# A hybrid decoder layer on one core: router transposes taken from the residual rows, ranks and slot table made tile by tile

## The chip, the cores and the metric

The kernel runs on one core of a Trainium2 chip. The metric is the device time of one execution in microseconds (us), the median of several runs.

## The reference

One layer of a decoder in float32, for 512 prompt tokens and 8 sample tokens, 1,024 wide. A mixer (two recurrent head groups and an output projection) is added to the residual x, and then a two-level mixture of experts:

```
x = x + mixer(rmsnorm(x))
xn = rmsnorm(x)
p_group = softmax(xn @ wg + bg);  group = argmax            # 4 groups
top-2 of 8 logits (xn @ we + be) inside that group          # 32 experts in all
y = x + sum over the 2 experts of w * ((silu(xn @ w1) * (xn @ w3)) @ w2)
out = rmsnorm(y)
```

An expert has w1 and w3 of 1,024 x 256 and w2 of 256 x 1,024, 3.1 MB together. All 32 are loaded in each execution, some 100 MB.

## The kernel before, in words

The program is written out engine by engine; on each engine instructions run in the order of the code, and engines wait for one another through semaphores. Nothing is planned by a scheduler.

Token rows are cut into five tiles, taken in the order of `TILE_ORDER`: tile 0 (128 rows), the tile of the 8 sample rows, then tiles 1, 2 and 3. This text calls them the first to the fifth tile. The mixer ends with the **output products**: `out_rows(i, half)` makes half of a tile's 1,024 output columns from the mixed rows `GY` and the weights `WC` (L1551; the short tile's products are L1399). VectorE adds them to the residual rows `X` (`residual`, L1245, for the short tile four chained adds a half, L1249).

The **router** works tile by tile beside the products. ScalarE sums squares of `X`, takes the root (L793, L795), VectorE inverts it (`invert_root`, L892), ScalarE scales the rows into `XS` (L797). TensorE transposes `XS` (L1374), VectorE copies the transposes with the gain into `XNT` (`evac_xt`, L887), TensorE makes the 36 logits (L1590), VectorE adds the bias (L1262) and runs `route`: some 17 small operations that choose the group and the two experts, make one-hots `OH` and token codes `OHV`, and add up the counts `CHO` and `CUM` (L1237). All tiles done, two products with a triangular and a full matrix of ones make every token's position at its expert (L1606), VectorE makes `RANK` from it (L1277), the number of rounds `NRND` (one round serves 64 tokens of each expert; here one is enough), ten slot one-hots `PM` (L1311), and 20 products of these with `OHV` (L1671) give the **slot table**: which token row stands in which of an expert's 64 slots. VectorE turns it into integers `DSTI` and `SRCI` (L1313, L1316).

SyncE's queue writes the scaled rows `XS` to DRAM (`xn_rows`), and after the fifth tile's it loads experts 2 and 3 (L439; experts 0 and 1 are loaded before the output products end). The **expert loop** takes experts in 16 pairs. GpSimd gathers a pair's 128 token rows from `xn_rows` by an indirect DMA (L624, L597), copying the index column first (L621, L594). TensorE transposes them (`turn`, L1617), VectorE copies with the gain (`xgt`, L1289), then the up products (`up`, L1629), the gate (L810, L1294), its transposes (L1639), and the down products (`down`, L1653), which GpSimd scatters to `expert_rows` (L609). Weights stand in four slots; SyncE loads the next w1 and w3 into a slot when its up product is done, ScalarE the next w2. A fifth place keeps one late expert's weights; it is loaded once the first two gathers have landed.

After the loop VectorE combines the expert rows with the residual (L1349) and the last norm follows.

## Time and profile before

| | us |
|---|---|
| median of 3 runs (627.41 to 628.8) | 628.06 |
| the profiled execution | 629.99 |
| its span, first to last instruction | 628.2 |
| PE (TensorE) busy in the span | 510.6 |
| DVE (VectorE) busy | 229.5 |
| ACT (ScalarE) busy | 142.6 |
| POOL (GpSimd) busy | 80.3 |

The DMA queues moved 144.62 MB, a mean of 230 GB/s over the span.

How to read the rows further down. A row of a timeline has start and duration in us, engine, line of the kernel, operation, output<-input by the program's names (buffer numbers left out) with shapes, and xcount for merged rows; in brackets the idle time of the engine ahead of it and what ended it. A `T` or `Vt` is a large buffer in which smaller ones lie: the gathered rows lie in `T`, the router's small tensors in `Vt`, the first experts' weights in `SLOT`. PE counts two records for a float32 product. POOL is GpSimd, SPq the DMA issues of SyncE. A row of the windows view has the stretch, its length, busy us of PE, PE's weight loads, DVE, ACT and POOL with instruction counts, the granted share of TensorE's clock (1.00 is 2.4 GHz, 0.50 is 1.2 GHz), the busy share of the 16 DMA engines, and GB/s.

### The profile page before, as it was taken

The page shows a single profiled execution, that of the slowest core. Times are in us where ns is not written, and L with a number is a line of the kernel's source. Part 1 is how long each engine was busy: PE and PEld are TensorE (multiplying, and loading weights), DVE is VectorE, ACT ScalarE, POOL GpSimd, SP SyncE. Part 2 cuts the span into 40 slices and gives each one's busy share as a digit, 9 for nine tenths or more (in the row PEclk, how much of TensorE's full clock was granted, in tenths as well). Part 3 has the DMA queues.
Part 4 walks back from the last instruction along what each step waited for, and adds up shares of the span by engine and source line. Part 5 has one row for each costly group of instructions (what it writes and reads, how often), then busy time and mean ns, then how long its engine had stood idle before and what let it go on. Part 6 is the DMA issues. An engine that isn't in the chain of part 4 may idle for free. (4 is left out here: it accounts for less than half of the span.)

```text
span 628.2 us, 6560 instructions
## 1 busy us (share of the span) xinstructions
PE 510.6 (81%) x2320; PEld 297.2 (47%) x2320; DVE 229.5 (37%) x519; ACT 142.6 (23%) x267; POOL 80.3 (13%) x129
## 2 busy tenths in 40 slices
PE   2899999999999997999945995959595959689700
PEld 2788888546888863454533332323232323223200
DVE  1274112295779757523373111111111111011157
ACT  6310124640343644221110010101000000001233
POOL 4000000010022111100002011111111110201114
PEclk9899999999999997999955996979697989979955
DMA  8503030313046152910095899999999999958363
GB/s 275 194 2 135 0 135 0 135 37 136 0 137 206 31 186 67 390 59 28 26 365 202 360 417 421 402 423 415 422 407 421 403 425 416 421 218 362 120 277 136
DMA packets 33150, 144.62 MB, mean 230 GB/s; under 512 B 6489, under 2 KB 6661, under 8 KB 20320
## 3 DMA queue, kind: packets, MB, share of 16 engines
q1 hardware_dynamic: 22264, 100.57, 40.8%
q10 hardware_dynamic: 3888, 28.31, 10.9%
q0 software_dynamic: 6976, 15.44, 7.4%
q8 instruction: 14, 0.23, 0.2%
q14 instruction: 8, 0.07, 0.0%
HBM read 137.49 MB, written 15.10 MB: 243 GB/s over the span
## 5 line engine op out<-in xcount | busy, mean ns | idle before, releaser
L1390 PE MATMUL ps<-XNT,WC 128*128 128x260 f32 x640 | 144.9, 386 | 1.2 <-PE ps L1390 0.6
L1390 PEld LDWEIGHTS ps<-XNT,WC 128*128 128x128 f32 x640 | 121.8, 192 | 23.4 <-issue 4.0
L1629 PE MATMUL ps<-WC,XRC 128*64 128x512 f32 x128 | 65.5, 671 | 2.2 <-DMA GY<-in_exp_w 2.2
L1629 PE MATMUL ps<-GY,XRC 128*64 128x512 f32 x128 | 65.5, 671 | 0.0
L1617 PE MATMUL ps<-IDENT,T 128*128 128x128 f32 x128 | 24.3, 351 | 47.6 <-DMA T<-xn_rows,GIDX 46.3
L1551 PE MATMUL ps<-WC,GY 128*128 128x512 f32 x128 | 58.7, 611 | 1.0 <-DVE GY L1184 0.5
L1629 PE MATMUL ps<-SLOT,XRC 128*64 128x512 f32 x240 | 57.7, 605 | 0.8 <-DMA SLOT<-in_exp_w 0.8
L1294 DVE TENSOR_TENSOR XRC<-ps,XRC 128x256 f32<-128x256 f32 x16 | 6.8, 424 | 113.0 <-ACT XRC L810 113.0
L810 ACT ACTIVATE XRC<-ps 128x256 f32<-128x256 f32 x16 | 6.1, 383 | 176.9 <-PE ps L1629 176.9
L1289 DVE TENSOR_TENSOR XRC<-ps,G 128x512 f32<-128x512 f32 x32 | 20.6, 686 | 64.5 <-PE ps L1617 64.5
L1617 PEld LDWEIGHTS ps<-IDENT,T 128*128 128x128 f32 x128 | 20.4, 207 | 49.4 <-issue 47.5
L609 POOL DMA_INDIRECT expert_rows<-T,SIDX x16 | 16.1, 1008 | 205.1 <-ACT T L824 192.1
L1629 PEld LDWEIGHTS ps<-WC,XRC 128*64 128x64 f32 x128 | 19.1, 156 | 42.8 <-issue 42.6
L1551 PEld LDWEIGHTS ps<-WC,GY 128*128 128x128 f32 x128 | 24.4, 196 | 29.5 <-issue 28.3
L1629 PEld LDWEIGHTS ps<-SLOT,XRC 128*64 128x64 f32 x240 | 17.8, 139 | 34.8 <-issue 33.1
L1653 PE MATMUL ps<-WC,XRC 128*64 128x512 f32 x128 | 28.9, 593 | 0.6 <-ACT XRC L814 0.6
L1653 PE MATMUL ps<-SLOT,XRC 128*64 128x512 f32 x120 | 28.8, 592 | 0.0
L1439 PE MATMUL ps<-WC,XNT 128*128 128x512 f32 x64 | 28.2, 596 | 0.3 <-DVE Vt L1022 0.3
L1299 DVE COPY T<-ps 128x512 f32<-128x512 f32 x16 | 11.1, 691 | 44.3 <-PE ps L1653 44.3
L1374 PE MATMUL ps<-IDENT,XS 128*128 128x128 f32 (+1 forms) x80 | 13.6, 320 | 13.5 <-ACT XS L669 13.4
L824 ACT ACTIVATE T<-ps 128x512 f32<-128x512 f32 x16 | 9.6, 597 | 64.5 <-issue 50.1
L1374 PEld LDWEIGHTS ps<-IDENT,XS 128*128 128x128 f32 (+1 forms) x80 | 11.7, 202 | 17.5 <-issue 10.0
(273 smaller groups left out, 594.9 us busy)
## 6 DMA issues: line engine op xcount, KB each, us to landing
SLOT<-in_exp_w SPq DMA_DIRECT2D x32, 1024.0 KB, 18.2
WC<-in_exp_w SPq DMA_DIRECT2D x18, 1024.0 KB, 7.9
GY<-in_exp_w SPq DMA_DIRECT2D x16, 1024.0 KB, 16.5
WC<-in_exp_w ACTq DMA_DIRECT2D x14, 1024.0 KB, 10.3
SLOT<-in_exp_w ACTq DMA_DIRECT2D x13, 1024.0 KB, 10.1
WC<-in_w_in SPq DMA_DIRECT2D x6, 2048.0 KB, 9.2
WC<-in_w_out SPq DMA_DIRECT2D x2, 2048.0 KB, 7.6
X<-in_x_prompt SPq DMA_DIRECT2D x4, 512.0 KB, 5.3
```

What stands on the lines that cost most here:

```text
L609: pool.indirect_dma_start(out=ye_dram, out_offset=bass.IndirectOffsetOnAxis(ap=SIDX[:, p, :].bitcast(U32), axis=0), in_=YO[p], in_offset=None,
L824: act.activation(YO[p][:, 0:512], PS[5][:, :], ACT.Copy).then_inc(s_ya, 1)
L1289: dve.tensor_tensor(XGT[p][:, 4 * j:4 * j + 4, :], PS[j][:, :].rearrange("p (k t) -> p k t", k=4), bc(G2[:, 4 * j:4 * j + 4], 2, P), ALU.m ...
L1294: dve.tensor_tensor(HG[p], PS[2 + p][:, FE:2 * FE], HS[p], ALU.mult).then_inc(s_hg, 1)
L1299: dve.tensor_copy(YO[p][:, 512:1024], PS[6][:, :]).then_inc(s_yd, 1)
L1374: ins = pe.transpose(ps[:, k * P:k * P + n], xv[:, 4 * j + k, :], IDENT[0:n, 0:n])
L1390: ins = pe.matmul(ps[:, 0:HALF], WC[:, j % 2, k, m * P:(m + 1) * P], XNT[:, k, hf * HALF:(hf + 1) * HALF], start=(k == 0), stop=(k == KD - 1))
L1439: ins = pe.matmul(ps[:, :], XNT[:, k, c * P:(c + 1) * P], WC[:, 1, k, :], start=(k == 0), stop=(k == KD - 1))
L1551: ins = pe.matmul(ps[:, :], rows, weights, start=(j == 0), stop=(j == 2 * NH - 1), skip_group_check=True)
L1617: ins = pe.transpose(PS[k // 4][:, (k % 4) * P:(k % 4 + 1) * P], xv[:, k, :], IDENT[:])
L1629: ins = pe.matmul(PS[2 + p][at:at + CAP, :], XGT[p][:, k, at:at + CAP], weights[two][0][:, :, k, :], start=(k == 0), stop=(k == KD - 1), t ...
L1653: ins = pe.matmul(PS[5 + half][at:at + CAP, :], HT[p][:, j, at:at + CAP], weights[two][1][:, j, half * 512:(half + 1) * 512], start=(j == ...
```

## The change

The router's transposes are taken from the residual rows `X` and no longer from the scaled rows `XS`; the factor 1/rms is multiplied in when the logits leave PSUM, together with the bias. `XS` is still made and written to DRAM, since the experts gather from it. The logits of a tile follow one product half after its transposes. Positions, ranks, slot one-hots and the piece of the slot table are made for each tile instead of once for all. The route has fewer operations (the padded group logits are compared in place, indices are used as integers, token codes are multiplied from the one-hots after the count). The first three gathers take their index column straight from `SRCI`. In the loop's start the first up product stands ahead of the second pair's transposes, and each up product waits for the copied transposes in two halves. One-hots and table for a next round are made at the end of a round.

```
+    for i in range(NT):
+        r += [("x2t", i, 0), ("x2t", i, 1), ("lg", i), ("pos", i)]
...
-                    pool.tensor_copy(GIDX[:, q, :], SRCI[:, q:q + 1]).then_inc(s_gi, 1)
-                    pool.wait_ge(s_gi, base + q + 1)
-                    pool.sem_inc(s_turn, 1)
-                    pool.indirect_dma_start(out=XG[q], out_offset=None, in_=xn_dram,
-                                            in_offset=bass.IndirectOffsetOnAxis(ap=GIDX[:, q, :].bitcast(U32), axis=0),
-                                            bounds_check=TOK - 1, oob_is_err=False).then_inc(s_xg[q], 16)
-                gather(base + 2, slice(2, 3), 0)
+                    fetch(q, SRCI[:, q:q + 1])
+                pool.wait_ge(s_tw, base + 1)
+                pool.sem_inc(s_turn, 1)
+                fetch(0, SRCI[:, 2:3])
...
-                rstep(dve.tensor_copy(EIX[:, c, :], TIX[:, c, 0:2]))
-                dve.tensor_tensor(WK[:, 1, c:c + 1], TOP[:, c, 1:2], TOP[:, c, 0:1], ALU.subtract).then_inc(s_rexp, 1)
                 for k in range(2):
-                    dve.tensor_scalar(OH[:, k, c, :], iota_e, EIX[:, c, k:k + 1], None, ALU.is_equal).then_inc(s_r, 1)
-                    dve.tensor_scalar(OHV[:, k, c, :], iota_e, EIX[:, c, k:k + 1], token_code[:, k, tile:tile + 1],
-                                      ALU.is_equal, ALU.mult).then_inc(s_r, 1)
-                rt[0] += 4
+                    dve.tensor_scalar(OH[:, k, c, :], iota_e, TIX[:, c, k:k + 1], None, ALU.is_equal).then_inc(s_r, 1)
+                rt[0] += 2
                 dve.wait_ge(s_r, rt[0])
                 rstep(dve.tensor_tensor(CHO[:, c, :], OH[:, 0, c, :], OH[:, 1, c, :], ALU.add))
                 n = ROWS[tile]
                 if n < P:
                     rstep(dve.tensor_copy(CUM[:, c + 1, :], CUM[:, c, :]))
-                rstep(dve.tensor_tensor(CUM[0:n, c + 1, :], CUM[0:n, c, :], CHO[0:n, c, :], ALU.add))
+                dve.tensor_tensor(CUM[0:n, c + 1, :], CUM[0:n, c, :], CHO[0:n, c, :], ALU.add).then_inc(s_oh, 1)
+                dve.tensor_tensor(WK[:, 1, c:c + 1], TOP[:, c, 1:2], TOP[:, c, 0:1], ALU.subtract).then_inc(s_rexp, 1)
+                for k in range(2):
+                    dve.tensor_scalar(OHV[:, k, c, :], OH[:, k, c, :], token_code[:, k, tile:tile + 1], None,
+                                      ALU.mult).then_inc(s_ohv, 1)
+                dve.wait_ge(s_oh, c + 1)
+
+            def rank(c):
+                ps = await_ps(dve, ("pos", c))
+                dve.wait_ge(s_ohv, 2 * c + 2)
+                rstep(dve.tensor_tensor(OH[:, :, c, :], OH[:, :, c, :], bc(ps[:, 0:NE], 1, 2), ALU.mult))
+                rstep(dve.reduce_sum(RANK[:, :, c], OH[:, :, c, :], AX_X))
+                dve.tensor_tensor(PM[:, c], bc(iota_s, 1, 2), bc(RANK[:, :, c], 2, CAP), ALU.is_equal).then_inc(s_pm, 1)
...
-            for i in range(NT + 2):
+            for i in range(NT + 1):
                 if i < NT:
                     residual(i, 0)
-                if i > 1:
-                    ps = await_ps(dve, ("lg", i - 2))
-                    n = ROWS[TILE_ORDER[i - 2]]
-                    read(dve.tensor_tensor(LG[0:n, i - 2, :], ps[0:n, 0:GROUPS + NE], RB[0:n, :], ALU.add), ("lg", i - 2))
+                if i > 0:
+                    c = TILE_ORDER[i - 1]
+                    n = ROWS[c]
+                    evac_xt("x2t", i - 1, G2, c)
+                    invert_root(NT + i - 1, c)
+                    dve.wait_ge(s_rstd, NT + i)
+                    ps = await_ps(dve, ("lg", i - 1))
+                    read(dve.scalar_tensor_tensor(out=LG[0:n, i - 1, :], in0=ps[0:n, 0:NL], scalar=RSTD[0:n, c:c + 1],
+                                                  in1=RB[0:n, :], op0=ALU.mult, op1=ALU.add), ("lg", i - 1))
+                    await_read(dve, ("lg", i - 1))
+                    route(i - 1, c)
                 if i < NT:
                     residual(i, 1)
-                if 1 <= i <= NT:
-                    evac_xt("x2t", i - 1, G2, TILE_ORDER[i - 1])
-                if i < NT:
-                    invert_root(NT + i, TILE_ORDER[i])
-                if i > 1:
-                    await_read(dve, ("lg", i - 2))
-                    route(i - 2, TILE_ORDER[i - 2])
-            dve.sem_inc(s_oh, 1)
-
-
-            ps = await_ps(dve, ("pos",))
-            pos = ps[:, 0:NT * NE].rearrange("p (i e) -> p i e", i=NT)
-            rstep(dve.tensor_tensor(OH[:], OH[:], bc(pos, 1, 2), ALU.mult))
-            rstep(dve.reduce_sum(RANK[:], OH[:], AX_X))
-            rstep(dve.reduce_max(CNT[:, 0:1], ps[:, NT * NE:(NT + 1) * NE], AX_X))
+                if 0 < i < NT:
+                    rank(i - 1)
+            rank(NT - 1)
...
+            def row_tables(r):
+                dve.wait_ge(s_tab, r + 1)
+                dve.tensor_scalar(DSTI[:, 0:NPAIR], PS[B_T][:, 0:NPAIR], float(BIG), None, ALU.add).then_inc(s_tabs, 1)
+                dve.wait_ge(s_tabs, r + 1)
+                dve.tensor_scalar(SRCI[:, 0:NPAIR], DSTI[:, 0:NPAIR], 1, None, ALU.arith_shift_right).then_inc(s_tabr, 1)
+
+            row_tables(0)
...
-                dve.wait_ge(s_rdone, r + 1)
-                for j in range(2 * NT):
-                    i, k = j // 2, j % 2
-                    dve.wait_ge(s_pmu, r * (2 * NT) + max(j - NPM + 1, 0) + 1)
-                    dve.tensor_scalar(PM[:, j % NPM, :], iota_s, RANK[:, k, i:i + 1], None, ALU.is_equal).then_inc(s_pm, 1)
...
+            def turn_rows(i):
+                c = TILE_ORDER[i]
+                pe.wait_ge(s_opr, 2 * i + 2)
+                transpose_rows("x2t", i, c, X[0:ROWS[c], c, :])
...
+            def positions(i):
+                ps = claim(pe, ("pos", i))
+                pe.wait_ge(s_oh, i + 1)
+                wide = 2 if i == NT - 1 else 1
+                for lhs, src, first in ((LTRI, CHO, True), (ONES, CUM, False)):
+                    ins = pe.matmul(ps[:, 0:wide * NE], lhs[:], src[:, i:i + wide, :].rearrange("p i e -> p (i e)"),
+                                    start=first, stop=not first)
+                written(ins, ("pos", i))
...
+            def slot_table(i):
+                n = ROWS[TILE_ORDER[i]]
+                for k in range(2):
+                    by_pair = OHV[0:n, k, i, :].rearrange("p (q two) -> p q two", two=2)
+                    for two in range(2):
+                        at = two * CAP
+                        ins = pe.matmul(PS[B_T][at:at + CAP, 0:NPAIR], PM[0:n, i, k, :], by_pair[:, :, two],
+                                        start=(i == 0 and k == 0), stop=(i == NT - 1 and k == 1), tile_position=(0, at),
+                                        skip_group_check=True)
+                return ins
+
+            def slot_table_of(i):
+                pe.wait_ge(s_ohv, 2 * i + 2)
+                pe.wait_ge(s_pm, i + 1)
+                return slot_table(i)
+
+            for i in range(1, NT):
+                out_rows(i, 0)
                 if i > 1:
-                    c = TILE_ORDER[i - 2]
-                    n = ROWS[c]
-                    ps = claim(pe, ("lg", i - 2))
-                    await_read(pe, ("x2t", i - 2, 1))
-                    for k in range(KD):
-                        ins = pe.matmul(ps[0:n, 0:GROUPS + NE], XNT[:, k, c * P:c * P + n], WR[:, k, :],
-                                        start=(k == 0), stop=(k == KD - 1))
-                    written(ins, ("lg", i - 2))
-                if 0 < i < NT:
+                    slot_table_of(i - 2)
+                turn_rows(i - 1)
+                if TILE_ORDER[i] < CH:
+                    out_rows(i, 1, part=(0, 2))
+                    logits(i - 1)
+                    out_rows(i, 1, part=(2, 2 * NH))
+                else:
                     out_rows(i, 1)
-                if 1 <= i <= NT:
-                    pe.wait_ge(s_xs, NT + i)
-                    transpose_rows("x2t", i - 1, TILE_ORDER[i - 1])
-                    bank, use = ROT[("x2t", i - 1, 1)]
-                    pe.wait_ge(s_written[bank], use + 1)
-                    pe.sem_inc(s_xst, 1)
-
-
-            ps = claim(pe, ("pos",))
-            pe.wait_ge(s_oh, 1)
-            for lhs, src, first in ((LTRI, CHO, True), (ONES, CUM, False)):
-                ins = pe.matmul(ps[:, 0:(NT + 1) * NE], lhs[:], src[:, :, :].rearrange("p i e -> p (i e)"), start=first, stop=not first)
-            written(ins, ("pos",))
+                    logits(i - 1)
+                positions(i - 1)
+            turn_rows(NT - 1)
+            slot_table_of(NT - 2)
+            logits(NT - 1)
+            positions(NT - 1)
+            slot_table_of(NT - 1).then_inc(s_tab, 1)
...
                 turn(base, 0, half_n)
+                up(base, 0, r, 0)
                 turn(base + 1, 1, half_n)
-                up(base, 0, r, 0)
                 turn_h(base, 0)
...
+                pe.wait_ge(s_pm, NT + r + 1)
+                for i in range(NT):
+                    ins = slot_table(i)
+                ins.then_inc(s_tab, 1)
```

On TensorE, from the short tile's products (8x512) to the third tile's: before,

```order
L1399 MATMUL ps6<-WC,GY 8x512 [waits y_normed,states_ready]
L1399 MATMUL ps6<-WC,GY 8x512 x7
L1399 MATMUL ps7<-WC,GY 8x512 [waits y_normed,states_ready]
L1399 MATMUL ps7<-WC,GY 8x512 x7
L1374 MATMUL ps1<-IDENT,XS 128x128 [waits rot_read1,rows_scaled]
L1374 MATMUL ps1<-IDENT,XS 128x128 x3
L1374 MATMUL ps2<-IDENT,XS 128x128 [waits rot_read2]
L1374 MATMUL ps2<-IDENT,XS 128x128 x3
L1551 MATMUL ps4<-WC,GY 128x512 [waits rot_written2,out_product_read]
```

and after, from inside the first tile's transposes (L1384), which stand behind the short tile's first half; L1409 is its second half, L1604 the logits, L1614 the positions and L1561 the third tile's products:

```order
L1384 MATMUL ps1<-IDENT,X 128x128 x3
L1384 MATMUL ps2<-IDENT,X 128x128 [waits rot_read2]
L1384 MATMUL ps2<-IDENT,X 128x128 x3
L1409 MATMUL ps7<-WC,GY 8x512 [waits y_normed,states_ready]
L1409 MATMUL ps7<-WC,GY 8x512 x7
L1604 MATMUL ps0<-WR,XNT 128x40 [waits rot_read1,rot_read0]
L1604 MATMUL ps0<-WR,XNT 128x40 x3
L1604 MATMUL ps0<-WR,XNT 128x40 [waits rot_read2]
L1604 MATMUL ps0<-WR,XNT 128x40 x3
L1614 MATMUL ps1<-Vt,LTRI 128x32 [waits chosen_counted,rot_read1]
L1614 MATMUL ps1<-Vt,ONES 128x32
L1561 MATMUL ps4<-WC,GY 128x512 [waits out_product_read]
```

The first tile's logits and positions moved ahead of the third tile's products, and the positions wait for VectorE's count of that tile (`chosen_counted`).

On TensorE, behind the last output product: before,

```order
L1551 MATMUL ps5<-WC,GY 128x512 x8
L1374 MATMUL ps1<-IDENT,XS 128x128 [waits rot_read1,rows_scaled]
L1374 MATMUL ps1<-IDENT,XS 128x128 x3
L1374 MATMUL ps2<-IDENT,XS 128x128 [waits rot_read2]
L1374 MATMUL ps2<-IDENT,XS 128x128 x3
L1590 MATMUL ps0<-WR,XNT 128x36 [waits rot_written2,rot_read2,rot_read0]
L1590 MATMUL ps0<-WR,XNT 128x36 x7
```

and after, where L1625 are table products:

```order
L1561 MATMUL ps5<-WC,GY 128x512 x6
L1614 MATMUL ps1<-Vt,LTRI 128x32 [waits chosen_counted,rot_read1]
L1614 MATMUL ps1<-Vt,ONES 128x32
L1384 MATMUL ps2<-IDENT,X 128x128 [waits rot_read2,out_product_read]
L1384 MATMUL ps2<-IDENT,X 128x128 x3
L1384 MATMUL ps0<-IDENT,X 128x128 [waits rot_read0]
L1384 MATMUL ps0<-IDENT,X 128x128 x3
L1625 MATMUL ps3<-Vt,T 64x16 [waits slot_onehots_ready,codes_ready]
L1625 MATMUL ps3<-Vt,T 64x16 x3
L1604 MATMUL ps1<-WR,XNT 128x40 [waits rot_read2,rot_read1]
L1604 MATMUL ps1<-WR,XNT 128x40 x3
L1604 MATMUL ps1<-WR,XNT 128x40 [waits rot_read0]
```

In front of both stand the last output products. Before, the fourth tile's transposes and logits stood behind them and the fifth tile's followed; after, only the fifth tile's do, between the fourth tile's positions and its piece of the table.

## Rows read from the trace of the kernel before

**Rows 1.** Windows view, before and in the expert loop; columns as named above.
```profile
331.00:355.00 24.00, 16.22 (x98) 9.09 (x98) 5.34 (x15) 0.84 (x3) 5.15 (x9) 0.69 0.64 237
355.00:549.00 194.00, 152.38 (x691) 59.14 (x688) 28.30 (x48) 15.05 (x36) 29.42 (x48) 0.89 1.01 416
```

**Rows 2.** Timeline of PE, output products with router work between them.
```profile
256.92 3.62 PE L1399 MATMUL ps<-WC,GY 128*8 128x512 f32 x32
260.66 1.16 PE L1374 MATMUL ps<-IDENT,XS 128*128 128x128 f32 x8
261.97 7.11 PE L1551 MATMUL ps<-WC,GY 128*128 128x512 f32 x16
268.92 1.87 PE L1590 MATMUL ps<-WR,XNT 128*128 128x36 f32 x16
...
310.27 1.05 PE L1374 MATMUL ps<-IDENT,XS 128*128 128x128 f32 x8
```

**Rows 3.** Timeline of DVE, short tile's adds, copies, bias, end of the count.
```profile
259.35 5.70 DVE L1249 TENSOR_TENSOR X<-ps,X 8x512 f32<-8x512 f32 x8
265.07 1.29 DVE L887 TENSOR_TENSOR XNT<-ps,G 128x512 f32<-128x512 f32 x2
...
321.54 0.20 DVE L1262 TENSOR_TENSOR Vt<-ps,RB 128x36 f32<-128x36 f32 x1 [0.45 <-PE ps L1590]
...
325.07 0.19 DVE L1237 TENSOR_TENSOR Vt<-Vt 128x32 f32<-128x32 f32 x1
```

**Rows 4.** Timeline of PE at a pause, and the windows view behind it.
```profile
238.71 1.05 PE L1504 MATMUL ps<-XS,QS 128*32 128x512 f32 x4 [1.97 <-DVE XS L1108]
...
240.00:247.00 7.00, 6.14 (x12) 2.78 (x11) 4.30 (x11) 4.03 (x7) 0.36 (x1) 0.51 0.16 48
```

**Rows 5.** Timelines of DVE and SP, from the last add to the loads.
```profile
310.47 0.69 DVE L1245 TENSOR_TENSOR X<-ps,X 128x512 f32<-128x512 f32 x1 [6.75 <-PE ps L1551]
...
312.70 0.16 DVE L892 RECIPROCAL RSTD<-RSTD 128x1 f32<-128x1 f32 x1 [0.35 <-ACT RSTD L795]
...
314.92 1.27 SPq L439 DMA_DIRECT2D WC<-in_exp_w  x2
```

**Rows 6.** Timelines of DVE, PE and POOL, from positions to the first transposes.
```profile
327.12 0.49 DVE L1277 TENSOR_TENSOR Vt<-Vt,ps 128x320 f32<-128x320 f32 x1 [1.86 <-PE ps L1606]
...
330.19 2.32 DVE L1311 TENSOR_SCALAR Vt<-IOF,RANK 128x64 f32<-128x64 f32 x10 [1.46 <-POOLq L588]
330.50 2.56 PE L1671 MATMUL ps<-Vt 128*64 128x16 f32 x40 [3.42 <-DVE Vt L1311]
...
333.40 0.17 DVE L1316 TENSOR_SCALAR SRCI<-DSTI 128x16 int32<-128x16 int32 x1
...
334.89 1.12 POOL L624 DMA_INDIRECT T<-xn_rows,GIDX  x1 [0.96 <-POOL GIDX L621]
...
338.48 1.96 PE L1617 MATMUL ps<-IDENT,T 128*128 128x128 f32 x8 [5.42 <-DMA T<-xn_rows,GIDX]
```

**Rows 7.** Landing times: first gathers, loop's, one at 341.65, last early expert load.
```profile
DMA to landing us min/median/max: 3.5/3.9/4.3
...
DMA to landing us min/median/max: 7.6/13.2/14.6
...
T<-xn_rows,GIDX POOLq DMA_INDIRECT x1, 8.9
...
WC<-in_exp_w SPq DMA_DIRECT2D x1, 1024.0 KB, 17.9
```

**Rows 8.** Timelines of DVE, PE and SP, first expert product and loads behind it.
```profile
340.49 1.29 DVE L1289 TENSOR_TENSOR XRC<-ps,G 128x512 f32<-128x512 f32 x2 [6.92 <-PE ps L1617]
...
343.73 8.11 PE L1629 MATMUL ps<-SLOT,XRC 128*64 128x512 f32 x32
...
352.46 2.18 SPq L439 DMA_DIRECT2D SLOT<-in_exp_w  x4
```

**Rows 9.** Timeline of DVE behind the expert loop.
```profile
602.74 3.92 DVE L1349 SCALAR_TENSOR_TENSOR X<-XNT,WK,X 128x1024 f32<-128x1024 f32 x3 [7.81 <-DMA XNT<-expert_rows]
```

More of the change, by code:

```diff
@@ L44 @@
 KEPT = NE - 3
-NPM = 4
+PAD = 8
+NL = PAD + NE
 NR = 3
@@ L586, in _, with fetch, gather @@
             pool.wait_ge(s_xn[1], 16 * 2)
+            pool.sem_inc(s_rdone, 1)
             pool.wait_ge(s_rnd, 1)
             rounds = pool.value_load(NRND[0:1, 0:1], min_val=1, max_val=MAX_ROUNDS)
-            def gather(n, q, p):
+            def fetch(p, index):
+                pool.indirect_dma_start(out=XG[p], out_offset=None, in_=xn_dram,
+                                        in_offset=bass.IndirectOffsetOnAxis(ap=index.bitcast(U32), axis=0),
+                                        bounds_check=TOK - 1, oob_is_err=False).then_inc(s_xg[p], 16)
+            def gather(n, q, p, copies):
                 pool.wait_ge(s_tw, n - 1)
@@ L1548, in out_rows @@
                 if c < CH:
-                    for j in range(2 * NH) if part is None else range(NH * part, NH * (part + 1)):
+                    for j in range(2 * NH) if part is None else range(*part):
                         rows, weights = products[j]
@@ L1560, in _ @@
             pe.wait_ge(s_sc, 4 * NH)
-            out_rows(0, 0, part=0)
+            out_rows(0, 0, part=(0, NH))
             head_o(NH - 1)
@@ L1569, in _ @@
             chunk(7)
-            out_rows(0, 1, part=0)
+            out_rows(0, 1, part=(0, NH))
             ps = claim(pe, ("htail",))
@@ new lines, in logits @@
+            def logits(i):
+                c = TILE_ORDER[i]
+                n = ROWS[c]
+                ps = claim(pe, ("lg", i))
+                for k in range(KD):
+                    if k % 4 == 0:
+                        await_read(pe, ("x2t", i, k // 4))
+                    ins = pe.matmul(ps[0:n, 0:NL], XNT[:, k, c * P:c * P + n], WR[:, k, :],
+                                    start=(k == 0), stop=(k == KD - 1))
+                written(ins, ("lg", i))
+            def positions(i):
[6 more added lines that the diff above has]
+                written(ins, ("pos", i))
```

109 lines of the change are left out of this document (44 added, 65 removed).

## The prediction

> **What bounds the kernel now.** I read the page's slices first: from about 355 us on the DMA digits stand at 9 without a break while TensorE shows gaps. The windows view puts numbers on it [rows 1]: from 355 to 549 us the DMA engines are busy 1.01 of the time at 416 GB/s, and TensorE only 152 of 194 us. The expert loop is bound by the bytes of the expert weights. In the 24 us ahead of it, 331 to 355, the DMA share is 0.64: 24 x 0.36 = **8.6 us in which the DMA engines stand idle** although bytes are still to come. So two dates decide the end: when the loads of experts 2 and 3 are issued (from there on the DMA engines could be busy to the end of the loop) and how much idle time remains behind that.
>
> Then the timeline, engine by engine, from the last mixer product to the first expert product. TensorE runs the output products back to back, with transposes (1.16 us) and logits (1.87 us) between them, until 310.27 [rows 2]. VectorE adds the last rows at 310.47, SyncE issues experts 2 and 3 from 314.92 [rows 5]. Router work goes on alone until the slot numbers stand (333.40), the first gather is issued at 334.89, and its transposes start at 338.48 [rows 6]. The first expert product starts at 343.73; when it is done SyncE frees two slots and streams, from 352.46 [rows 8].
>
> **Part by part.** *A. The new wait behind the first tile.* The second tile in order is the one of 8 sample rows: its two products take 3.62 us together [rows 2], while VectorE needs 5.70 us for its eight chained adds, 0.71 each [rows 3]. After the change TensorE has, in this order, half of those products (256.92 to 258.7), the first tile's transposes (to 260.0), the other half (261.9), the first tile's logits and its positions, and only then the third tile's products. VectorE does four adds from 258.8 (2.85 us, to 261.6), copies the transposes (two copies, 1.29 us, [rows 3]) and ends at 262.9; the first half of the logits can start at 262.3. They end near 264.0. The positions wait for the route. Before, from the row that adds the bias (321.54) to the end of the count (325.07 + 0.19) is 3.7 us [rows 3]; the change drops a copy and two casts from it and moves three small operations behind it, six operations of about 0.19 us like the two in these rows, 1.1 us in all, leaving 2.6 to 2.7. So the count is there at 266.8. TensorE stands still 0.5 + 2.9 = **3.4 us**, with all later output products queued behind the wait. Bounds: 2 (half the logits overlap better) and 4.5 (semaphore hops). In the later rounds the product halves of 7 us hide the same chain.
>
> *B. Work moved ahead of the last product.* The fourth tile's transposes (1.2) and logits (1.7) now stand ahead of it. Positions for three tiles: two products of 32 columns, 4 records, like a logits record of 1.87 / 16 = 0.12 us [rows 2], so 0.45 each, 1.3. Three pieces of the slot table: 8 records each; the 40 of before took 2.56 us, 0.064 each, at the lower clock [rows 6], so between 0.26 and 0.51 each; I take 0.35, 1.0 in all. Sum **5.2 us**.
>
> The Trainium skill (TensorE: Matmul & The Clock Gate, the section "Wait — 56ns, not 53.3ns?") says that products issued back to back never start less than about 25 ns apart however few columns they have. No row here shows table products at full clock; by that figure, as an estimate, the three pieces would cost 24 x 0.025 = 0.6 us, and the forecast would be 0.4 us lower.
>
> *C. The clock.* The rows show what a pause does: TensorE stood idle 1.97 us before 238.71, with little work around it, and from 240 to 247 us it was granted 0.51, the lower level of 1.2 GHz, though it was busy 6.14 of 7 us [rows 4]. The pause of part A is longer. If some 6.8 us at half speed follow it as well, they fall on the third tile's products and cost up to 3.4 us. I take **2.7**, since part of the low stretch may lie on the pause itself; bounds 0 and 3.4.
>
> *D. From the last product to the loads.* Before, the last add starts at 310.47, the reciprocal at 312.70, the loads at 314.92 [rows 5]. After, the reciprocal stands behind the fourth tile's rank step (0.8, three short operations) and the two copies (1.29): + **0.6 us**. SyncE's queue is unchanged: it still writes the last normed rows before it loads. ScalarE no longer waits for transposes; it waited for the adds anyway. So the loads are issued at 3.4 + 5.2 + 2.7 + 0.6 = **11.9 us later**, 326.8.
>
> *E. From the last add to the first gather.* Before, 334.89 - 310.47 = 24.4 us. After: add 0.7, rank step 0.8, copies 1.3, second half of the logits 1.0, bias 0.2, route to the count 2.4, positions 1.2 (before 1.86 for 192 columns), last rank step 0.8, round count 0.6, GpSimd's reading of it 1.46 (the idle time before the first slot one-hot), 0.96 ahead of an indirect DMA, gaps 0.3: 11.7 us [rows 6]. Only one table piece of five is left behind the last rank, and it and the slot numbers lie beside the round count. The last add is 11.9 - 0.6 = 11.3 later, at 321.8, so the first gather is issued at **333.5** instead of 334.89. Of the index copies two are dropped (0.2 each).
>
> *F. The landing.* Before, the first gathers found the DMA engines nearly empty: 3.5 us; in the loop they take 13.2 in the median; the one issued beside the kept expert's load took 8.9 [rows 7]. Before, the last of the loads of experts 2 and 3 landed 17.9 us behind its issue [rows 7], so after the change they are still moving until about 345, right over both gathers. I take 8.9: 342.4, against 338.4 before. Transposes 1.96 and half a copy 0.7 later (the first product no longer stands behind the second pair's transposes; before it started 3.2 us behind the first copy, 340.49 [rows 8]), it starts at 345.2: **+1.5 us**.
>
> *G. What that makes of the end.* By bytes: loads 11.9 later, at most 8.6 us of idle time removed: **+3.3 us**. By the first product: +1.5. The later of the two holds, because the stream of the loop queues behind the same engines. Nothing in the loop is changed but its index counts. The one-hots, table products and slot numbers for a next round, now at the end of each round (about 3 us), lie under the scatter and the 7.8 us that VectorE waits for expert rows before 602.74 [rows 9]; without that cover they would cost 3.
>
> **The sum** against the profiled execution's own time: 629.99 + 3.3 = 633.3. That execution is 1.9 above the median of 628.06, so the median becomes 631.4; I write 631.3.
>
> **Rivals.** *1. The clock stays up, or the pause is shorter.* 11.9 - 2.7 - 8.6 = +0.6, 628.7: no change. For it: a logits-and-transposes mix elsewhere kept its clock. Against: a shorter pause did lower it [rows 4]. The Trainium skill's advice (same page, "Why this matters for your kernels") warns of long gaps between bursts of matmuls; by its measure the pause of part A would just pass, and this rival would hold. 0.22.
>
> *2. Faster: the gathers, not the bytes, set the loop.* In the loop TensorE's long waits end on gathers, not on weights. If the first gather lands 3.5 us after issue in spite of the loads, at 337.0, the first product starts at 339.8, 3.9 us earlier, and if all that follows moves with it: 624.1. It decides where a gather lands less than 7.4 us behind its issue. Against: 8.9 in the nearest row, and DMA 1.01 busy. The Trainium skill (DMA: Bandwidth & Descriptors, "Queues, rings and completion order") says that each DMA engine takes turns between queues packet by packet, by which a gather beside a full queue should about double, as an estimate from the 3.5 us to 7.0 us, just inside that bound. The rows of the loop disagree. 0.15.
>
> *3. Both gathers late.* With the loop's 13.2 us they land at 346.7 and 348.6, the kept expert's load, which waits for both, leaves the engines idle another 3 us: +6, 634.4. 0.12.
>
> **Chances.** Forecast 0.48 (own range 629.6 to 632.8), rivals 0.22, 0.15, 0.12, the rest 0.03. The range 625.8 to 634.4 leaves out most of rival 2 and a tail of rival 3. Faster and slower begin at 0.2%, 1.3 us, about what a measurement of this kernel can tell: faster 0.17, same 0.23, slower 0.60.
>
> **What would show it.** A TensorE wait of 2.5 to 3.5 us on VectorE's count near 264 us; a clock of 0.5 in the 7 us behind it; the last product ending near 321; loads of experts 2 and 3 issued near 327; DMA share near 1 from 328 to the loop's end; first gather issued near 333.5 and landing 7 to 10 us later. The prediction fails if the pause is absent, or if the loop's end moves less than the date of those loads minus 8.6.

## The result, and the profile after

The changed kernel takes 631.8 us (median of 11 executions, 629.88 to 633.71), the kernel before 628.06 beside it on the same chip (625.25 to 628.8). The ratio is 1.0066, 95% interval [1.0044, 1.0089]: the change makes the kernel slower by 0.7%, some 4 us. The profiled execution of after took 629.88, its fastest; that of before took 629.99 and was a long one. The ends of the two traces therefore nearly coincide (span 628.1 and 628.2), and only the medians show the loss. Dates inside the traces can still be compared.

The timeline of PE that answers to [rows 2]: the short tile's products (L1409) in two halves around the first tile's transposes, then logits, positions and the third tile's products.

```profile
256.93 1.90 PE L1409 MATMUL ps<-WC,GY 128*8 128x512 f32 x16
258.77 1.16 PE L1384 MATMUL ps<-IDENT,X 128*128 128x128 f32 x8
259.86 1.90 PE L1409 MATMUL ps<-WC,GY 128*8 128x512 f32 x16
262.62 1.95 PE L1604 MATMUL ps<-WR,XNT 128*128 128x40 f32 x16 [0.86 <-DVE XNT L883]
267.90 0.60 PE L1614 MATMUL ps<-Vt,LTRI 128*128 128x32 f32 x2 [3.33 <-DVE Vt L1228]
268.31 0.61 PE L1614 MATMUL ps<-Vt,ONES 128*128 128x32 f32 x2
268.74 6.62 PE L1561 MATMUL ps<-WC,GY 128*128 128x512 f32 x11
```

The bracket at 267.90 is the new wait: 3.33 us until VectorE has added up the first tile's count (L1228). The windows view shows the clock behind it, first the 7 us with the wait, then the next 7 us:

```profile
265.00:272.00 7.00, 4.10 (x8) 2.36 (x9) 6.15 (x24) 1.10 (x2) 0.00 (x0) 0.52 0.20 81
272.00:279.00 7.00, 7.00 (x30) 3.60 (x29) 1.02 (x4) 0.34 (x2) 0.00 (x0) 0.99 0.00 0
```

From 268.7 to 272 TensorE is busy without a gap and is granted half its clock: the new wait has brought the lower level, 1.2 GHz, with it. Then DVE, the rows that answer to [rows 3, 5, 6]: last add, reciprocal, the count, the slot numbers.

```profile
321.65 0.69 DVE L1250 TENSOR_TENSOR X<-ps,X 128x512 f32<-128x512 f32 x1 [2.14 <-PE ps L1561]
...
324.36 0.15 DVE L888 RECIPROCAL RSTD<-RSTD 128x1 f32<-128x1 f32 x1
...
328.56 0.19 DVE L1228 TENSOR_TENSOR Vt<-Vt 128x32 f32<-128x32 f32 x1
...
331.89 0.17 DVE L1291 TENSOR_SCALAR SRCI<-DSTI 128x16 int32<-128x16 int32 x1
```

SyncE and GpSimd, the loads of experts 2 and 3 and the first gathers:

```profile
326.56 1.28 SPq L437 DMA_DIRECT2D WC<-in_exp_w  x2
...
344.86 0.81 SPq L437 DMA_DIRECT2D XNT<-in_exp_w  x2
...
353.33 2.00 SPq L437 DMA_DIRECT2D SLOT<-in_exp_w  x4
```

```profile
333.27 1.11 POOL L590 DMA_INDIRECT T<-xn_rows,SRCI  x1 [81.31 <-issue]
334.69 1.01 POOL L590 DMA_INDIRECT T<-xn_rows,SRCI  x1 [0.30 <-issue]
```

PE at the start of the expert loop, and the windows that answer to [rows 1]:

```profile
341.39 1.97 PE L1662 MATMUL ps<-IDENT,T 128*128 128x128 f32 x8 [9.75 <-DMA T<-xn_rows,SRCI]
```

```profile
331.00:355.00 24.00, 12.63 (x58) 5.94 (x58) 3.52 (x9) 2.05 (x3) 3.29 (x4) 0.66 1.01 409
355.00:549.00 194.00, 155.38 (x696) 60.33 (x696) 29.00 (x49) 15.07 (x36) 29.62 (x49) 0.89 1.01 414
```

From the last add to the first gather's issue the kernel now takes 11.6 us instead of 24.4. The last add itself is 11.2 us later, at 321.65 instead of 310.47. The first gather is thus issued only 1.6 us earlier, and now lands beside the loads: its transposes start at 341.39, 2.9 us later than in [rows 6], and the first up product at 344.14 (343.73 before [rows 8]). The hole of the DMA engines, 0.64 busy from 331 to 355 [rows 1], is closed: 1.01.

### The profile page after: what moved, and what is told of

It reads as the page before. It is cut to its first block and busy times, and to the rows that moved or that the text cites. A ratio compares the mean times of both kernels' runs of the same rounds, so it can differ in the third digit from the quotient of the medians.

```text
span 628.1 us, 6673 instructions
## 1 busy us (share of the span) xinstructions
PE 512.4 (82%) x2376; PEld 297.6 (47%) x2376; DVE 229.6 (37%) x512; ACT 142.8 (23%) x267; POOL 78.7 (13%) x126
## 5 line engine op out<-in xcount | busy, mean ns | idle before, releaser
L1400 PE MATMUL ps<-XNT,WC 128*128 128x260 f32 x640 | 143.3, 383 | 1.2 <-PE ps L1400 0.6
L1675 PE MATMUL ps<-WC,XRC 128*64 128x512 f32 x128 | 65.3, 669 | 2.3 <-DMA GY<-in_exp_w 2.3
L1675 PE MATMUL ps<-GY,XRC 128*64 128x512 f32 x128 | 65.3, 669 | 0.0
L1561 PE MATMUL ps<-WC,GY 128*128 128x512 f32 x128 | 61.0, 627 | 2.1 <-DVE GY L1180 2.1
L1561 PEld LDWEIGHTS ps<-WC,GY 128*128 128x128 f32 x128 | 24.8, 201 | 29.9 <-issue 27.4
L1675 PEld LDWEIGHTS ps<-SLOT,XRC 128*64 128x64 f32 x240 | 18.1, 140 | 36.7 <-issue 34.0
L1449 PEld LDWEIGHTS ps<-WC,XNT 128*128 128x128 f32 x64 | 11.9, 190 | 16.0 <-issue 14.9
L1675 PEld LDWEIGHTS ps<-GY,XRC 128*64 128x64 f32 x128 | 19.0, 155 | 0.0
```

The costliest lines, as they stand in the source:

```text
L1400: ins = pe.matmul(ps[:, 0:HALF], WC[:, j % 2, k, m * P:(m + 1) * P], XNT[:, k, hf * HALF:(hf + 1) * HALF], start=(k == 0), stop=(k == KD - 1))
L1449: ins = pe.matmul(ps[:, :], XNT[:, k, c * P:(c + 1) * P], WC[:, 1, k, :], start=(k == 0), stop=(k == KD - 1))
L1561: ins = pe.matmul(ps[:, :], rows, weights, start=(j == 0), stop=(j == 2 * NH - 1), skip_group_check=True)
L1675: ins = pe.matmul(PS[2 + p][at:at + CAP, :], XGT[p][:, k, at:at + CAP], weights[two][0][:, :, k, :], start=(k == 0), stop=(k == KD - 1), t ...
```

## The experiments

Twelve kernels, each timed in five rounds against the kernel before. The table has, from each one's profiled execution, the last add of the output products, the issue of the first load of experts 2 and 3, that of the first gather, the start of the first up product, the issue of the last expert load of the loop, and the busy share of the DMA engines from the first of these loads to the last; then the median and the ratio to the kernel before.

| kernel | last add | loads | gather | up product | last load | DMA share | median | ratio |
|---|---|---|---|---|---|---|---|---|
| before | 310.47 | 314.92 | 334.89 | 343.73 | 562.59 | 0.95 | 628.06 | 1 |
| after | 321.65 | 326.56 | 333.27 | 344.14 | 562.84 | 0.99 | 631.8 | 1.0066 |
| e1 | 313.78 | 318.68 | 325.40 | 336.60 | 555.13 | 0.99 | 624.9 | 0.9969 |
| e2 | 320.99 | 331.06 | 332.62 | 343.48 | 560.02 | 1.00 | 631.4 | 1.0075 |
| e3 | 316.71 | 321.62 | 328.26 | 339.29 | 562.21 | 0.97 | 628.56 | 1.0033 |
| e4 | 309.17 | 313.62 | 333.20 | 339.48 | 563.07 | 0.94 | 628.37 | 1.0017 |
| e5 | 320.15 | 325.05 | 331.77 | 345.38 | 562.65 | 0.98 | 631.63 | 1.0061 |
| e6 | 316.14 | 321.04 | 327.72 | 341.28 | 558.54 | 0.98 | 625.6 | 0.9968 |
| e7 | 316.19 | 333.50 | 327.81 | 334.20 | 569.49 | 0.97 | 632.67 | 1.0079 |
| e8 | 319.87 | 337.21 | 331.50 | 337.83 | 567.67 | 0.99 | 638.11 | 1.0184 |
| e9 | 315.00 | 315.72 | 327.46 | 338.43 | 562.41 | 0.95 | 626.9 | 0.9989 |
| e10 | 309.61 | 310.32 | 334.03 | 342.86 | 560.83 | 0.93 | 628.34 | 1.0020 |
| e11 | 322.94 | 323.66 | 335.50 | 346.32 | 567.45 | 0.96 | 632.71 | 1.0103 |
| e12 | 311.69 | 312.41 | 324.17 | 335.09 | 557.28 | 0.96 | 625.67 | 0.9992 |

The intervals of the ratios are 0.002 to 0.0035 to either side, so two kernels of the table can be told apart from about 2 us on. The kernel before was timed beside each group of experiments and took 627.48 to 628.06; a difference between two experiments is therefore best taken from how far each is from the kernel before beside it, or from the ratios. Executions of one kernel differ by 3 to 7 us, the profiled ones too, so a single date is good to 1 or 2 us.

One stretch of the profiles repeats far better than the dates do: from the short tile's first product (TensorE) to the last add (VectorE). What scatters its dates lies ahead of it. It holds what parts A, B and C of the prediction price:

| order of the router work | start of the short tile's products | to the last add |
|---|---|---|
| before, e4, e10 | 256.92, 255.61, 256.06 | 53.55, 53.56, 53.55 |
| after, e2, e5, e8, e11 | 256.93, 255.35, 255.30, 254.27, 257.07 | 64.72, 65.64, 64.85, 65.60, 65.87 |
| e3: as after, the wait filled | 254.05 | 62.66 |
| e1, e6, e7, e9, e12: positions later | 254.60, 256.96, 257.01, 255.84, 252.52 | 59.18, 59.18, 59.18, 59.16, 59.17 |

The change made it 11.8 us longer in the mean of its five profiles (65.3 against 53.55).

**e1: is it the wait behind the short tile?** The first tile's positions move from ahead of the third tile's first half to behind it, its piece of the table one place further:

```
+                if i == 2:
+                    positions(0)
-                if i > 1:
+                if i > 2:
                     slot_table_of(i - 2)
                 turn_rows(i - 1)
+                if i == 2:
+                    slot_table_of(0)
...
-                positions(i - 1)
+                if i > 1:
+                    positions(i - 1)
```

> The changed kernel with one move: the first tile's positions product stands behind the third tile's first product half, and its table piece behind the second tile's transposes, so that TensorE has no reason to pause at 264 us. Theory (the bytes behind the date of the loads of experts 2 and 3 set the end): the pause of 3.3 us and the 3.4 us that the half clock costs are gone, the loads are issued near 320.0 instead of 326.6, the clock stays 1.00 from 252 us until the router's tail, and as the DMA engines stay busy the whole gain arrives: 6.5 us less than the changed kernel, about 625.3, ratio to before 0.995 to 0.997. Rival A (the clock drop costs nothing): loads near 323.3, about 628.5. Rival B (the end hangs on something behind the router's tail, not on these dates): no change from 631.8.

Measured 624.9 us, 0.9969 [0.9948, 0.9989]: some 2 us less than the kernel before beside it, and some 6 less than the changed kernel (6.1 by the ratios; 6.3 when each median is taken against the kernel before beside it). PE in the profile, from the logits on:

```profile
260.28 1.95 PE L1604 MATMUL ps<-WR,XNT 128*128 128x40 f32 x16 [0.86 <-DVE XNT L883]
262.06 7.11 PE L1561 MATMUL ps<-WC,GY 128*128 128x512 f32 x16
269.01 0.30 PE L1614 MATMUL ps<-Vt,LTRI 128*128 128x32 f32 x2
```

No wait behind the logits, the products at full clock (clock 1.00 from 262 to 270), and the last add 6.2 us earlier behind the short tile's first product (59.18 instead of 65.3 in the mean). The profiled execution shows more, 7.9 us between the two last adds, but 2.3 of them were there already at the logits (260.28 against 262.62), ahead of everything that this edit moves. The reader can see the same positions at 0.30 here and at 0.60 behind the wait, at half clock.

**e3: wait and clock apart.** Three products of 128x512 whose result is not used stand in the wait:

```
+                if i == 1:
+                    for _ in range(3):
+                        pe.matmul(PS[B_SD][:, :], GY[:, 0, 0:P], WC[:, 0, 0, :], start=True, stop=True, skip_group_check=True)
                 positions(i - 1)
```

> The changed kernel with three extra products of 512 columns (about 2.6 us, into a bank whose old content is already read and which the third tile's product overwrites) between the first tile's logits and its positions, so that TensorE is busy in the pause while everything else keeps its dates. It does no other work more or less. Theory (the clock drop behind the pause costs up to 3.4 us): the granted clock stays 1.00 through 272 us, the last output product ends and the loads are issued about 3.4 us earlier, near 323.2, and the time is about 3.3 us below the changed kernel, 628.5, ratio to before near 1.001. Rival (the low clock costs nothing, the wait alone does): no difference from the changed kernel, 631.8.

Measured 628.56, 1.0033 [1.0009, 1.0057]: 2 to 3 us less than after (2.1 by the ratios, 2.7 by the medians against the kernel before beside each). PE, then the window over the filled wait and the products behind it:

```profile
261.51 2.82 PE L1649 MATMUL ps<-WC,GY 128*128 128x512 f32 x6
265.01 0.38 PE L1614 MATMUL ps<-Vt,LTRI 128*128 128x32 f32 x2 [0.68 <-DVE Vt L1228]
```

```profile
262.00:269.00 7.00, 6.32 (x19) 2.87 (x18) 6.15 (x24) 0.99 (x2) 0.00 (x0) 1.00 0.42 167
```

TensorE waits for the same count and loses the same time to it (from the logits' start to the positions 5.28 us, in after 5.28 too), but keeps its clock. The stretch to the last add splits the loss: 65.3 - 62.66 = 2.7 us are the half clock (2.1 to 3.2 over the five profiles), 62.66 - 59.18 = 3.5 the wait.

**e2: is it the date of the loads?** SyncE waits for the slot table ahead of the loads of experts 2 and 3 (`sp.wait_ge(s_tab, 1)`).

> The changed kernel with SyncE's loads of experts 2 and 3 held back until the slot table is written, near 331.7 instead of 326.6. Theory (bytes behind that date): 5.1 us later loads, no idle DMA time to absorb them, so 5 us more than the changed kernel, about 636.8, ratio to before 1.014. Rival (the first gathers and the first product set the end): the gathers find emptier DMA engines and land 3.5 to 6 us after their issue at 333.3, the first product starts near 340 instead of 344.1, and the end comes 2 to 4 us earlier, 628 to 630.

Measured 631.4, 1.0075 [1.0048, 1.0103]. The loads came 5.2 us later behind the last add than in the changed kernel (10.1 instead of 4.9), and it cost 0.6 us by the ratios, uncertain by 2.2: the full price of 5.2 is excluded, and so is the rival's gain, for its premise fell too (the transposes start 8.1 us behind the gather's issue, as in after). Part of the reason is in the windows view, from the first load to the last of after and of this kernel:

```profile
326.56:562.84 236.28, 179.54 (x804) 71.68 (x806) 37.39 (x79) 18.25 (x43) 33.91 (x54) 0.86 0.99 404
```

```profile
331.06:560.02 228.96, 182.65 (x792) 71.07 (x794) 33.88 (x58) 17.51 (x40) 34.04 (x54) 0.86 1.00 412
```

236.28 x 404 is 95.5 MB, 228.96 x 412 is 94.3: 1.1 MB, the last rows and the final gain (0.5 MB each), moved ahead of the loads in time that was idle, 2.8 us at 408 GB/s. The other 2.4 us are of the size of the idle time left in after (236.28 x 0.01), which this profile doesn't have; the shares are rounded to 0.01, so this part is not shown.

**e4: the start of the loop alone**, on the kernel before: first up product ahead of the second transposes, waiting in halves.

```
                 turn(base, 0, half_n)
-                turn(base + 1, 1, half_n)
                 up(base, 0, r, 0)
+                turn(base + 1, 1, half_n)
```

> The kernel before with one part of the change: at the loop's start the first up product stands ahead of the second pair's transposes, and up products wait for the copied transposes in halves. Theory (bytes): the first product starts near 341.2 instead of 343.7, the two slots come free near 349.9, but the kept expert's load holds the engines until 352, so that only the idle stretch between 352 and 355 goes, 1.65 us: 626.4, ratio to before 0.997 to 0.998. Rival (the first product sets the end): the whole 2.5 us, 625.5, ratio 0.996. Rival (neither): no change.

Measured 628.37, 1.0017 [0.9997, 1.0038]. The up product started 2.5 us sooner behind the gather (6.3 us instead of 8.8) and nothing came of it: 628.37 is neither the 626.4 of the bytes nor the 625.5 of the first product. The fourth gather moved from 345.10 to 351.55.

**e5 and e6: the same question from the other side.** The changed kernel and e1 get the loop's start of before back.

> The changed kernel with the start of the expert loop as before: the second pair's transposes and copies stand ahead of the first up product again, so the second pair's rows are read at once and the gather for the fourth pair is issued at about 346 instead of 355.1. Theory 'the order of the start costs', from the four runs before this one: kernels with the new start end 3 to 4 us later than the kernel before at the same date of the first up product (343.5 and 344.1: ratios 1.0075 and 1.0066, against 1 for the kernel before at 343.7), because their fourth gather is issued 10 us later. Then this kernel, whose first up product moves only some 1.5 us back (to about 345.6), should gain 2 to 3 us on the changed one: about 629, ratio 1.002. Rival 'the date of the first up product': by the slope of 0.9 us for each us between the first of those runs (336.6, 624.9) and the changed kernel (344.1, 631.6), 1.5 us later make 633, ratio 1.009. The prediction's own step, the bytes behind the date of the loads, would leave it at 631.6.

> The kernel with the positions of the first tile moved behind the third tile's first half (the first of the runs before, 624.9, ratio 0.997), now also with the start of the loop as before. Theory 'the order of the start costs': another 2 to 3 us less, 622.5, ratio 0.992. Rival 'the date of the first up product': 1.5 us later, 626.2, ratio 0.998. Bytes: unchanged, 624.9.

Measured 631.63 and 625.6, against 631.8 and 624.9 with the new start. After e4 I had supposed that the new start costs 2 to 4 us; that fell, and so did the rival that the end follows the date of the first up product (it starts 25.2 us behind the last add in e5 and 25.1 in e6, against 22.5 and 22.8 with the new start, and the end is no later). The order at the start of the loop is worth nothing that these runs could tell, in either direction.

**e7 and e8: loads held back until both first gathers have landed**, in e1 and in the changed kernel:

```
             sp.wait_ge(s_opr, 2 * NT)
+            for i in range(2):
+                sp.wait_ge(s_xg[i], 16)
             for e in range(2, 4):
```

> The kernel with the positions of the first tile moved (624.9), in which the loads of experts 2 and 3 also wait until both first gathers have landed. These then find the DMA engines nearly empty, land 3.5 us behind their issue at about 325.4 and 326.9 instead of 9, and the first up product starts at about 332 instead of 336.6; the loads are issued at about 330.5 instead of 318.7 and land some 18 us later, 348, while the second pair's up product wants them at about 344. If the date of the first up product and of the gathers decides: 4.6 x 0.9 less, 621, ratio 0.989, less up to 4 us of waiting for the weights of experts 2 and 3, so 621 to 625. If the bytes behind the loads decide: the DMA engines stand idle some 8 us more than in 624.9, 632.5, ratio 1.008.

> The changed kernel, in which the loads of experts 2 and 3 wait until both first gathers have landed: they are issued at about 338.5 instead of 326.6. The prediction's step G (bytes behind the date of these loads) gives +12 less the idle time that could still be taken out, which is none in the changed kernel: 643, ratio 1.025. If the date of the gathers and of the first up product decides: first gathers land at 336.8 and 338.2 instead of 341.4 and 343.4, the first up product starts at about 339.7, 4.4 us earlier, 627.6 by the slope of 0.9, plus up to 5 us of waiting for the weights of experts 2 and 3: 627.6 to 633, ratio 1.000 to 1.009.

Measured 632.67 and 638.11: by the medians 7.8 us more than e1 and 6.3 more than after, by the ratios 6.9 and 7.4. The first gather now landed 3.6 us behind its issue, and the up product came 18 us behind the last add instead of 22.5. PE in e8:

```profile
335.08 1.97 PE L1664 MATMUL ps<-IDENT,T 128*128 128x128 f32 x8 [5.22 <-DMA T<-xn_rows,SRCI]
337.83 9.56 PE L1677 MATMUL ps<-SLOT,XRC 128*64 128x512 f32 x32 [0.78 <-DVE XRC L1303]
```

A gather that lands early and an up product that starts early do not help when the loads are 12.4 us later. The price is less than 12.4 for the reason seen in e2: 93.8 MB (230.46 x 407) were left to move instead of 95.5, 4 us. So the bytes do bind here, though 638.11 is not the 643 that they alone would make.

**e9, e10, e11: the loads earlier.** w1 and w3 of expert 2 are issued as soon as the last product is added, ahead of the last row write; e9 is built on e1, e10 on before, e11 on after.

```
+                if i == NT - 1:
+                    sp.wait_ge(s_opr, 2 * NT)
+                    load_w13(2, 2)
                 sp.wait_ge(s_xs, NT + i + 1)
...
-                load_w13(e, e)
+                if e > 2:
+                    load_w13(e, e)
```

> The kernel with the positions of the first tile moved (624.9, ratio 0.997), in which SyncE issues w1 and w3 of expert 2 (2 MB) as soon as the last output product is added, ahead of the last tile's row write, instead of behind it: at about 314.6 instead of 318.7. Theory 'bytes': from the issue of the loads to the last load the runs so far took 236 us plus the idle time of the DMA engines, so some 3.6 us of idle time filled ahead of the old date should come off the end: 621.3, ratio 0.991. Rival 'the dates of the gathers': the row write and the gathers behind it are not earlier, at best the same, so 625 or a little more, ratio 0.997 to 1.000.

> The kernel before with the same early load of expert 2 (issued at about 311.3 instead of 314.9). In this kernel the DMA engines run dry behind those loads and stand idle until the first gathers have landed, so the theory of bytes says that the idle time only moves: 628, ratio 1.000. If the date of the loads alone decided, it would be 3.6 us less, 624.4, ratio 0.994.

> The changed kernel (631.6, ratio 1.0066) with the same early load of expert 2, issued at about 322.5 instead of 326.6. Bytes: 3.6 us less, 628.0, ratio 1.001. Dates of the gathers: unchanged or a little later, 631.6 to 632.6, ratio 1.007 to 1.008.

Measured 626.9 (0.9989), 628.34 (1.0020) and 632.71 (1.0103): nowhere a gain that the runs could tell; e9 took 1.3 (ratios) to 2.0 us (medians) more than e1, within the uncertainty. The simple theory of bytes predicted e10 and failed in e9 and e11. The windows of e9 show part of why:

```profile
315.72:330.00 14.28, 5.15 (x44) 4.61 (x44) 6.23 (x31) 5.47 (x8) 2.12 (x2) 0.68 0.91 349
330.00:350.00 20.00, 12.55 (x55) 6.03 (x56) 3.00 (x5) 0.77 (x2) 1.87 (x3) 0.72 0.83 335
350.00:562.41 212.41, 167.04 (x739) 64.24 (x740) 30.59 (x51) 15.45 (x37) 29.93 (x50) 0.86 0.97 395
```

and its SyncE queue, what follows those loads:

```profile
321.89 0.67 SPq L390 DMA_DIRECT2D WC<-in_exp_w  x1
338.25 0.81 SPq L437 DMA_DIRECT2D XNT<-in_exp_w  x2
```

The kept expert's load waits for both gathers and is issued at 338.25, later than its loads last: the DMA engines are 0.83 busy from 330 to 350. The hole that the changed kernel had closed is open again: 20 x 0.17 = 3.4 us, most of the 4.2 us by which the loads came earlier behind the last add. e11 has the same hole (0.81 from 338 to 358). A larger part of e9's idle time, 212.41 x 0.03 = 6.4 us, lies in the loop from 350 on, where e1 has some 2 (205.13 x 0.01); e11 and e12 have 4 and 6 there. What opens these small holes deep in the loop no run here shows. The gather, whose rows are written behind 2 MB of loads, is also issued 0.9 us later behind the last add (12.5 instead of 11.6).

**e12: an older wait filled.** To e9 are added two unused products of 32x512 ahead of the last pair of sample states, where TensorE waits 1.97 us [rows 4].

```
+                if j == 3:
+                    for _ in range(2):
+                        pe.matmul(PS[B_OS][64:96, :], QS[:], WC[:, 0, 0, :], start=True, stop=True,
+                                  tile_position=(0, 64), skip_group_check=True)
                 pe.wait_ge(s_sst, 2 * j + 2)
```

> The first kernel of this call (early load, positions moved), in which TensorE's older pause of 1.97 us ahead of the last pair of sample states (at about 237 us, in all kernels so far) is filled with two products of 32 x 512 into a bank range that is rewritten next; they compute nothing that is used. In the profiles so far the clock was 0.5 for some 7 us behind that pause in most executions and 1.0 in one. If the pause causes it, the output products start up to 3.4 us earlier: 618 to 619.5, ratio 0.985 to 0.987, and the spread between executions (now up to 4 us) shrinks. If the clock falls there for another reason, nothing changes: 621.3.

Measured 625.67, 0.9992 [0.9967, 1.0016], against 626.9 of e9: 1.2 us less, within the uncertainty of some 2 us and well under the 3.4 that were hoped for, and the spread stayed (624.12 to 629.5). In its profile the clock was 1.00 from 236 to 260. But it was 1.00 there in the profiles of e3, e5 and e10 too, which keep the old wait; in the ten other profiles with that wait it was 0.86. [rows 4] showed one of the ten. In the four profiles with full clock the short tile's products start 16.9 us behind the products that follow the wait, in the ten others 18.1 to 20.0. So the half clock costs 1.2 to 3.0 us here where it occurs, 1.3 in the mean over the thirteen, as an estimate, which is the size of e12's gain; that the wait is its cause, one profile doesn't show. What makes the rest of the spread between executions stays open.

## Why the prediction was right

631.3 was predicted, 631.8 measured, with the sign right.

**A, the wait: right.** 0.5 + 2.9 us were predicted on TensorE, 0.86 + 3.33 measured, 0.8 more. The logits end near 264.5, the count comes at 267.75 instead of 266.8. e1 takes the second of the two waits away, and 3.5 us go with it (62.66 - 59.18).

**B, the work ahead of the last product: right.** Positions are 0.30 and 0.39 us, overlapping, 0.46 together (269.01 to 269.47 in e1), a table piece 0.41, of which 0.35 pass before the next product starts (270.52 to 270.87), against 0.45 and 0.35 predicted. e1, which has this work, the first wait of 0.86 and not the second, needs 59.18 - 53.55 = 5.6 us more than before; 5.2 + 0.5 were predicted. The Trainium skill ("TensorE: Matmul & The Clock Gate", "Wait — 56ns, not 53.3ns?") has about 25 ns as the least distance between the starts of products; the eight records of a table piece take 0.35 us to the next start, 44 ns each, so the 0.2 for a piece that was worked out from that least distance was too low here and the price from the row right.

**C, the half clock: right.** 2.7 us predicted; e3 keeps the wait, takes the half clock away and gains 2.7 in the stretch (2.1 to 3.2) and 2.1 to 2.7 in the time. That the mean hits the number to the tenth is luck; the range of 0 to 3.4 was wide. Rival 1 (the clock stays up) fell in the profile. The Trainium skill's advice in the same page ("Why this matters for your kernels") against long gaps between bursts of matmuls agrees with the 3.33 us wait here.

**D, the loads: right.** 326.8 predicted, 326.56. The last add was to be 11.3 us later. Behind the short tile's first product it is 11.2 later in the profiled pair (64.72 against 53.55) and 11.8 in the mean of the five profiles with the changed order.

**E, the first gather: right.** 333.5 predicted, 333.27, and 11.7 us behind the last add predicted, 11.6 measured. In part this is luck, since two groups of terms were off and cancelled: from the end of the copies to the bias 1.6 us instead of 1.0, and from the last rank step to the gather's issue 2.4 instead of 3.3.

**F, the landing: right.** 8.9 us taken; transposes start 8.1 us behind the issue, and the DMA rows of these gathers have 8.0 to 10.1. Rival 3's 13.2 and rival 2's 3.5 did not occur. The first product came at 344.14 instead of 345.2. The Trainium skill ("DMA: Bandwidth & Descriptors", "Queues, rings and completion order") has each DMA engine take turns between queues; doubling 3.6 us, the landing in e8 with the loads held back, gives 7.2, as an estimate, close to the 8.1 measured.

**G, the end: the number right, the reason too simple.** The sum was +11.3 for the last add and -8.0 behind it, +3.3. The stretch to the last add grew by 11.8 and the time by only 3.7 (medians) to 4.1 us (ratio), so what lies behind the last add became 7.7 to 8.1 us shorter. But the step said that the loads' date decides once the hole is closed, "the later of the two holds". It doesn't by itself: 5.2 us later cost nothing that could be measured (e2), 4 us earlier gained nothing (e9, e10, e11), and 12.4 later cost 6.3 to 7.8 (e7, e8). The date of the first up product doesn't decide by itself either (e4, e5, e6, e8). What the runs show in its place: from the first load to the last, the DMA engines need 234 us of busy time (236.28 x 0.99; before 247.67 x 0.95 = 235), and the rest is holes. The loads of experts 2 and 3 cover the engines for some 18 us; the next load waits for the first gathers. In the changed kernel the cover just reaches: loads at 326.56, kept expert's load at 344.86. Loads earlier alone open a hole behind (3.4 us in e9), later alone opens one ahead. Only where both move together, with the last add (e1, e3), does the end follow: the last add comes 6.2 us earlier in e1 and 2.7 in e3, and their times are 6.1 to 6.3 and 2.1 to 2.7 us below after's. That two events must move together fits all runs; the holes deep in the loop of e9, e11 and e12 are outside this account.

The prediction's own test, that the loop's end should move by at least the delay of the loads less 8.6, failed in the profiled pair: the loads are 11.6 later, the last load of the loop is issued at 562.84 instead of 562.59. Idle time fell from 12.4 (247.67 x 0.05) to 2.4 us, 10.0 instead of 8.6; the rest is the pair's executions, a long one of before and a short one of after. That these explain it was not shown by a second profile of each.

## What to carry to other kernels

Work that is moved up into a row of products is free only if its inputs are there: before moving it, compare the cover ahead of it with the chain that it waits for, here 1.9 us of short-tile products and 1.95 of logits against 8.0 us from the end of the tile's transposes (259.9) to its count (267.9). One place later it was hidden by 7 us of products, and the same change became a gain (0.9969). Where the clock falls behind such a wait, price it nearly twice: here 3.5 us for the wait and 2.7 for the half clock. And where a stream of loads is fed by two events, ask which of them leaves a hole in the DMA engines: here, moving one alone moved the hole.

## What was not expected of the hardware

The half clock behind a wait is not certain: behind TensorE's 1.97 us wait it was there in the profile of before (0.50 from 240 to 244) and not in that of e10, which has the same program up to there (1.00). Behind the wait of 3.33 us it was there in all five profiles (0.91 from 262 to 300, against 1.00 in e1 and e3). A gather of 128 rows landed 3.6 us behind its issue on idle DMA engines, 8 to 10 beside 6.3 MB of loads. The executions of one program differ by 7 us (before: 623.52 to 630.92 in 28 of 29, and 633.09 in one), more than the whole effect of this change, while their medians repeat within 0.6 us. And yet within these executions the 53.55 us from the short tile's first product to the last add repeat to 0.01 us: what differs between executions lies elsewhere.
